# A transformer layer on eight cores: SyncE limits the weight loads under way to two

**Trace summary.** One profiled execution on the slowest core, in us unless ns is written; L12 is line 12 of the kernel. 1 busy time (PEld: TensorE's weight loads), 2 busy tenths in 40 slices (PEclk: granted clock), 3 DMA queues, 4 the chain that ended last, 5 costly groups with the idle time before them and its releaser, 6 DMA issues.

```text
span 953.2 us, 8752 instructions; the slowest of 8 cores (949.1 to 953.2 us)
## 1 busy us (share of the span) xinstructions
PE 771.3 (81%) x3212; PEld 562.2 (59%) x3212; DVE 772.3 (81%) x829; ACT 473.9 (50%) x559; POOL 31.4 (3%) x38
## 2 busy tenths in 40 slices
PE   5477778789777889877999899998877788877885
PEld 1266566457565779765777766665554555555553
DVE  5999999777777687777868699998888888787886
ACT  5121214760111125432258588876776676766663
POOL 1000001000000030000000500000000000000000
PEclk9999999989889988996768778999999999999998
DMA  8999999999999999999999979999999999999995
GB/s 263 341 331 347 335 336 336 336 335 340 337 338 335 339 308 331 337 339 333 341 315 301 349 216 341 339 345 333 338 348 340 336 342 337 342 340 336 341 339 220
DMA packets 43662, 313.00 MB, mean 328 GB/s; under 512 B 4866, under 2 KB 5011, under 8 KB 5731
## 3 DMA queue, kind: packets, MB, share of 16 engines
q1 hardware_dynamic: 43348, 311.01, 96.6%
q0 software_dynamic: 272, 1.44, 0.6%
HBM read 311.91 MB, written 0.52 MB: 328 GB/s over the span
## 4 chain that ended last, share of the span: by engine, by line
DMA 56%; PE 25%; DVE 13%; ACT 3%; issue 1%; SPq 1%; DVEq 0%; ACTq 0%
DMA raw<-in_w_in 16%; DMA raw<-in_w_ada 14%; DMA raw<-in_w_gu 13%; DVE w_lo L981 6%; DMA raw<-in_w_down 5%; DMA late_raw<-in_w_down 5%; PE PS L419 5%; PE PS L420 4%; ACT w_hi L723 3%; DVE raw L988 3%; DMA late_raw<-in_w_ada 3%; PE PS L623 2%; PE PS L624 1%; PE PS L427 1%; PE PS L487 1%
## 5 line engine op out<-in xcount | busy, mean ns | idle before, releaser
L723 ACT ACTIVATE w_hi<-raw 128x1024 fp32r<-128x1024 f32 x332 | 337.1, 1052 | 350.2 <-DMA raw<-in_w_in 269.8
L981 DVE TENSOR_TENSOR w_lo<-raw,w_hi 128x1024 fp32r<-128x1024 f32 x332 | 395.2, 1226 | 107.1 <-ACT w_hi L723 106.2
L988 DVE CUSTOM_DVE_ANT_0 raw<-raw,cs 128x2048 f32<-128x2048 f32 x92 | 210.9, 2303 | 18.7 <-DMA raw<-in_w_ada 18.3
L419 PE MATMUL PS<-w_hi,h 128*128 128x512 f32 x352 | 157.7, 448 | 41.1 <-DVE w_lo L981 29.5
L419 PEld LDWEIGHTS PS<-w_hi,h 128*128 128x128 f32 x352 | 68.5, 195 | 103.0 <-DVE w_lo L981 54.5
L420 PE MATMUL PS<-w_lo,h 128*128 128x512 f32 x280 | 113.7, 406 | 0.0
L419 PE MATMUL PS<-w_hi,f_parts 128*128 128x512 f32 x172 | 78.5, 456 | 26.8 <-DVE w_lo L981 21.7
L449 PE MATMUL PS<-Hs,w_hi 128*128 128x512 f32 x128 | 54.6, 427 | 35.5 <-DVE w_lo L981 35.5
L981 DVE TENSOR_TENSOR late_lo<-late_raw,w_hi 128x1024 fp32r<-128x1024 f32 x58 | 68.6, 1221 | 12.1 <-ACT w_hi L723 12.1
L487 PE MATMUL PS<-w_hi,Hs 128*128 128x512 f32 x128 | 53.8, 420 | 23.4 <-DVE w_lo L981 23.4
L419 PEld LDWEIGHTS PS<-w_hi,f_parts 128*128 128x128 f32 x172 | 34.6, 201 | 56.9 <-DVE w_lo L981 36.8
(11 more groups left out here) (186 smaller groups left out, 1051.9 us busy)
## 6 DMA issues: line engine op xcount, KB each, us to landing
raw<-in_w_ada SPq DMA_DIRECT2D x93, 1024.0 KB, 19.7
raw<-in_w_gu SPq DMA_DIRECT2D x70, 1024.0 KB, 24.9
raw<-in_w_in SPq DMA_DIRECT2D x48, 1024.0 KB, 18.7
raw<-in_w_down SPq DMA_DIRECT2D x36, 1024.0 KB, 26.1
late_raw<-in_w_gu SPq DMA_DIRECT2D x18, 1024.0 KB, 25.2
raw<-in_w_out SPq DMA_DIRECT2D x13, 1024.0 KB, 22.2
late_raw<-in_w_down SPq DMA_DIRECT2D x8, 1024.0 KB, 24.3
xh<-in_x SPq DMA_DIRECT2D x4, 1024.0 KB, 11.7
```

The costliest lines, as they stand in the source:

```text
L419: pe.matmul(bank(b), stationary(k), hi, start=k == 0, stop=False)
L723: act.activation(w_hi[:, hi_half(n)], raw_half(n), ACT.Copy).then_inc(hi_made, 1)
L981: dve.tensor_tensor(lo_half(n), raw_half(n), w_hi[:, hi_half(n)].bitcast(F32), ALU.subtract)\
L988: dve.tensor_tensor_reduce(block, block, cs[:, :], 1.0, 0.0, ALU.mult, ALU.add, modp[:, b:b + 1]).then_inc(ada_done, 1)
```

**Starting point.**

- device time, median of 3 runs: 958.5 us (956.26 to 962.43)
- the profiled execution: 955.03 us, span 953.2 us on its slowest core
- spans of the 8 cores: 949.1 to 953.2 us
- TensorE busy: 771.3 us (81% of the span)
- VectorE busy: 772.3 us (81%)
- ScalarE busy: 473.9 us (50%)
- moved by DMA: 313.00 MB, mean 328 GB/s
- chain that ended last: DMA 56%, PE 25%, DVE 13%, ACT 3%

**Computes.**

```python
mod = cs @ w_ada + b_ada                    # cs = silu(c); six vectors of 2048
h = rms_norm(x, norm1_g) * (1 + sc1) + sh1
proj = h @ w_in                             # q, k, v of two groups of 8 heads
na_o = rms_norm(neighbourhood_attention(na_q, na_k, na_v, na_rpb), na_out_g)
da_o = differential_attention(da_q, da_k, da_v, t5_table, lam)   # then normed
x = x + g1 * (concat([na_o, da_o]) @ w_out)
h2 = rms_norm(x, norm2_g) * (1 + sc2) + sh2
x = x + g2 * ((silu(h2 @ w_gate) * (h2 @ w_up)) @ w_down)        # width 5632
return rms_norm(x, final_g)
```

**Modification.** Ahead of its other waits, each load from the third on now waits until the load two positions earlier in the stream has landed on all 16 engines. The order, the slots, the other waits and the sizes stay.

```diff
@@ -56,6 +56,7 @@
 LATE_SLOTS = 2
 SLOTS = RING + LATE_SLOTS
 HI_RING = 4
+UNDER_WAY = 2
 KPH = HALF // NCOL
@@ -364,6 +365,8 @@
         def _(sp):
             def load(pos):
                 kind, n = STREAM[pos]
+                if pos >= UNDER_WAY:
+                    landed(sp, pos - UNDER_WAY)
                 if BEFORE[pos] is None and SLOT[pos] >= RING:
                     sp.wait_ge(w_used, H_OUT)
                 if BEFORE[pos] is not None:
```

**Effect.** Slower: a run takes 11.8% more time than it did.

The kernel became slower: 1072.4 us (median of 4 runs, 1066.3 to 1075.4) against 958.9 us (4 runs). The ratio is 1.1176, with a 95% interval of 1.1137 to 1.1215. The loss is 113.5 us, or 0.39 us for each of the 292 loads. The profiled execution took 1075.39 us, with a span of 1073.6 us on its slowest core, core 7.

The account below looks back on a forecast made before the run. The prediction took the kernel to be bound by its loads. With 1.4 us of slack at each load it expected some 0.01 us lost a load, 3 us over 292 loads, giving 961 us, between 945 and 992.

Parts of the forecast that it names:

- loads bound the kernel: Between 580 and 760 us transfer queues are busy throughout at 341 GB/s; TensorE works 151.89 of 180 us, VectorE 153.84.
- no byte and no slot is taken away: Load stream: six of the queued loads become slots that stand empty until their issue; data arrives at the same pace.
- the only term on the path: At each load, the second load keeps the engines busy while the next starts; expected loss some 0.01 us a load.
- the slack: At each landing, 1.4 us left for engines finishing at different times: 3.08 us of transfer against 1.6 us.
- 3.08 us of transfer under way: The load still under way when another lands: 1.049 MB at 341 GB/s takes 3.08 us.
- 1.6 us from landing to the next data: After each landing: 0.33 us of issue plus about 1.3 us fixed latency, estimated from the two end stores.
- The way to the other side: Engines spread beyond 1.4 us under eight cores' load, early ones run dry: 29 us, 988 us; slower by over 1%: 0.34.
- The gain that the prediction left possible: Engines held closer together read with less contention, gaining about 1%, 949 us; chance of faster by over 1%: 0.21.

**Why the prediction was wrong.**

The measured cause: with two loads under way the next load's round trip, 4.89 us from issue to landing when one load is under way alone, is as long as an engine needs to move two loads (2 x 2.47 us). Almost nothing is left over for an engine that lands late. When one does, the others run dry, stand idle until the next load reaches them and begin again with slow packets. With three loads under way the kernel took 944.1 us, 0.997 of the kernel before; with two 1072.4 us, 1.118; with one 1472.2 us.

That loads bound the kernel, that no byte and no slot is taken away, and that the only term on the path is whether the second load keeps the engines busy while the next one starts: this held. The chain of work that ended last in the changed kernel is DMA to 98%, and SyncE, which had waited for slots, waits for landings in their place.

The step that failed is the slack: "1.4 us is left for engines that finish at different times", 3.08 us of transfer under way less 1.6 us from landing to the next data. By these figures it is 1.48. Both terms were mis-sized, and the spread of the engines was not sized at all, though the landings of the kernel before already have it at 4.2 us (median).

- The 1.6 us came from two stores of 256 KB at the quiet end of the kernel and the issue's own time. With one load under way the same overhead, of a read with eight cores at work, measured 4.89 - 2.47 = 2.42 us. The first packets after a pause are part of it: 975 ns in place of 309. The Trainium skill, page "DMA: Bandwidth & Descriptors", section "Anatomy of one DMA — SWDGE (gpsimd) path", fits a transfer issued by GpSimd as about 2.0 us and the bytes at 436 GB/s. By it 1 MB takes 4.4 us, an estimate; the 4.89 us measured on SyncE's queue lie above it.
- The 3.08 us was the mean pace of a full queue. An engine that is not held up moves its 64 KB of a load, 8 packets of 309 ns, in 2.47 us, and then it is dry. Cover must be counted with the fastest engine's time, not with the mean pace.

With both right, the slack is 0.05 us and not 1.4 us. The 2.42 us hold 0.5 us by which the engines of that run finish apart, so by these terms about half a us of spread is free and no more; with two loads under way they finished 1.69 us apart (median). The loss measured 0.39 us a load where the prediction took 0.01.

The way to the other side was named rightly, engines that spread by more than the slack and run dry, but it was priced at 0.1 us a load and 988 us; by the packet records of the changed kernel idle engines account for 1.02 of the 1.93 ms of engine time lost and slower packets for 0.90. Its condition, the load of eight cores, was not needed. On one core alone the change cost 9.2% (832.6 to 909.5 us). Near the end its loads landed 81 us later, and 73 of these were lost by 426 us, nearly all of that time with one engine about a load behind the others. Late in the run, where the engines were 0.4 us apart, the same two loads under way brought a load every 2.49 us, at 400 GB/s against 403 before the change.

The gain that the prediction left possible, less contention from engines held together, is not seen: with three loads under way the engines are closer together than before (2.6 us in place of 4.2 us), and the packets take 388 ns on average, as before.

Open: what makes one engine fall a whole load behind, and why it stays there, was not tried. On one core after 430 us, 14 lags of 1.3 to 2.0 us each followed a 16 KB packet of the queue that the profile names `instruction`, and were made up within three loads. The lasting lag before 426 us, and the 1.69 us by which the engines finish apart on eight cores, have no cause shown. And with each load issued as two column halves, 2 MB under way took 1.0941 of the kernel before and 3 MB 1.051, a step of 1.04 where whole loads have one of 1.12: if the cut costs the same at both, about a third of the loss stays with 2 MB in halves. Of the engine time between these two runs, 0.56 of 0.72 ms is packets that take longer (209 in place of 202 ns) and 0.17 ms is idle; why the packets take longer is not settled.

**What to carry to other kernels.**

Whether a shallow queue keeps the DMA engines busy is a sum over one engine: all loads under way, the one just issued included, at its fastest packet time, against the whole round trip of a load in an empty queue, plus whatever more the engines finish apart than they do there. Here that is 2 x 2.47 = 4.94 us or 3 x 2.47 = 7.41 us against 4.89 us. Three loads of 1 MB were enough; two were not, as the engines finished 1.69 us apart, and the eight before the change brought nothing more. The round trip is best read from a run with one load under way; a long time to landing in a full queue says nothing of it, for most of it is queueing.

**What the runs showed of the hardware.**

- A load's 16 engines finish far apart: in the kernel before, with up to eight loads queued, 4.2 us between the first and the last engine (median), more than a whole load. That queue hides it: the engines stood idle for 0.37 of 15.25 ms.
- The same 8 KB packet takes 309 ns for most of the packets, but 388 ns on average with eight cores reading at 338 to 341 GB/s each. One core alone read at 400 to 403 GB/s in its late stretch.
- A transfer to 64 of the 128 partitions took 577 ns per 8 KB packet (mean), where most packets to 128 take 309. A 4 KB packet to 128 partitions mostly took 159 ns, and 202 to 209 on average. Cutting loads by rows cost far more than the wait it was to soften (1341.5 us against 1072.4 with whole loads), and cutting by columns about 5%.
